# Hybrid decoder layer on eight cores: queries and keys transposed by DMA from blocks laid out by GpSimd, and two banks for the attention sums

### What does this kernel compute?

```python
mod = silu(c) @ w_ada + b_ada; sh1, sc1, gt1, sh2, sc2, gt2 = split(mod, 6)
hn = rms_norm(x, g_mix) * (1 + sc1) + sh1
mq, mk, mv, fq, fk, fv, f_logit = split(hn @ w_in)        # 3 x 512, 3 x 512, 8
# MoBA heads: QK-norm, rotary on 16 of 64 dims, blocks of 256 keys; a query keeps
# its top-3 past blocks by q . mean(k), plus its own block, causal
# FoX heads: QK-norm, s = q.k/8 + cum[q] - cum[k] with cum = cumsum(log_sigmoid(f_logit)), causal
o = concat([moba(mq, mk, mv), fox(fq, fk, fv, f_logit)])
x = x + gt1 * (o @ w_out)
hn = rms_norm(x, g_ffn) * (1 + sc2) + sh2
u = causal_depthwise_conv3(hn @ w_up) + conv_b            # 2 x 2816 channels
a, val = split(u, 2)
x = x + gt2 * ((silu(a) * val) @ w_down)
```

### What was edited?

Only head 0 keeps its transposes on TensorE. For heads 1 to 15 GpSimd copies the queries and the keys of the head from their slab into two staging blocks of 16 x 128 columns (zero beyond 72), and SyncE transposes each block by one DMA of 2048 columns into the double-buffered `qt` and `kt`. TensorE waits for these two transfers at a head's first slot. The bank that held transposes becomes a second bank for the attention sums, used in turn by the query chunks, and the rule that pushed some products into the next slot goes. The loads of w_out and the reload of x move from SyncE's queue to GpSimd's, between its copies; two of the three first loads of w_up wait for the last transposed blocks.

```diff
@@ sync_program
-        for pr in range(8):
-            if pr == 5:
-                e.wait_ge(qk_ps, 32)
-                for p_ in range(8):
-                    if p_ >= 2:
-                        e.wait_ge(wout_sb, p_ - 1)
-                    e.dma_start(out=stage[p_ % 2], in_=woutv[:, p_, :]).then_inc(wout_in[p_ % 2], 16)
-            if pr == 6:
-                e.wait_ge(wout_sb, 8)
-                for i in range(9):
-                    e.dma_start(out=x1[:, i, :], in_=x_t[i]).then_inc(x_in[i], 16)
-            if pr == 7:
-                e.wait_ge(qk_ps, 64)
-                for i in range(9, NT):
-                    e.dma_start(out=x1[:, i, :], in_=x_t[i]).then_inc(x_in[i], 16)
-            for c in range(4):
-                e.wait_ge(o_sb, 4 * (2 * pr + 1) + c + 1)
-                e.dma_start_transpose(out=oT[:, pr, c * 512:(c + 1) * 512]...).then_inc(oT_in[pr % 2][c], 16)
+        def out_T(pr, c):
+            e.wait_ge(o_sb, 4 * (2 * pr + 1) + c + 1)
+            e.dma_start_transpose(out=oT[:, pr, c * 512:(c + 1) * 512]...).then_inc(oT_in[pr % 2][c], 16)
+
+        def qk_T(hg, t_):
+            e.wait_ge(stg_sb[t_], hg)
+            if hg >= 3:
+                e.wait_ge(s_ps, SLOTS * (hg - 1))
+            e.dma_start_transpose(out=(qt, kt)[t_][hg % 2].rearrange("p (i t) -> p i t", i=NT),
+                                  in_=stg[t_].rearrange("p i w -> p (i w)")).then_inc(qkT_in[t_][hg % 2], 16)
+
+        for hg in range(16):
+            if hg < 15:
+                qk_T(hg + 1, 0)
+            if hg % 2 == 0 and hg > 0:
+                out_T(hg // 2 - 1, 3)
+            if hg < 15:
+                qk_T(hg + 1, 1)
+            if hg % 2 == 1:
+                for c in range(3):
+                    out_T(hg // 2, c)
+        out_T(7, 3)
@@ pool_program
-        for p_ in range(8):
-            e.wait_ge(wout_in[p_ % 2], 16 * (p_ // 2 + 1))
...
-            e.tensor_tensor(out=woutb[:, p_, :], in0=stage[p_ % 2], in1=gtb[:, 0:1024], op=ALU.mult).then_inc(wout_sb, 1)
-        for m in range(3):
+        e.wait_ge(pj_ps, NU)
+        e.dma_start(out=wupb[2], in_=wup_v[:, 2]).then_inc(wup_in[2], 16)
+        for t_ in range(2):
+            e.memset(stg[t_], 0.0).then_inc(k_pool, 1)
...
+        for hg in range(1, 16):
+            QS, KS, VS, W, h = head_cfg(hg)
+            if hg == 8:
+                e.wait_ge(cum_sb, 27)
+            for t_ in range(2):
+                if hg >= 2:
+                    e.wait_ge(qkT_in[t_][(hg - 1) % 2], 16 * nth(hg - 1))
+                e.tensor_copy(out=stg[t_][:, :, 0:W], in_=(QS, KS)[t_][:, :, h, 0:W]).then_inc(stg_sb[t_], 1)
+            if hg == 9:
+                e.wait_ge(stg_sb[0], 7)
+                load_wout(0)
+                load_wout(1)
+            elif 10 <= hg < 14:
+                for p_ in (2 * (hg - 10), 2 * (hg - 10) + 1):
...
+                    e.tensor_tensor(out=woutb[:, p_, :], in0=stage[p_ % 2], in1=gtb[:, 0:1024], op=ALU.mult).then_inc(wout_sb, 1)
+                    if p_ + 2 < 8:
+                        e.wait_ge(wout_sb, p_ + 1)
+                        load_wout(p_ + 2)
+            elif hg >= 14:
+                e.wait_ge(wout_sb, 8)
+                if hg == 15:
+                    e.wait_ge(stg_sb[0], 15)
+                    e.wait_ge(stg_sb[1], 15)
+                for i in (range(9) if hg == 14 else range(9, NT)):
+                    e.dma_start(out=x1[:, i, :], in_=x_t[i]).then_inc(x1_in[i], 16)
+        for m in range(2):
+            e.wait_ge(qkT_in[m][1], 16 * nth(15))
             e.dma_start(out=wupb[m], in_=wup_v[:, m]).then_inc(wup_in[m], 16)
@@ pe_program, the loop over slots
-                if s_ == 0:
-                    e.wait_ge(qk_sb, 4 * hg + 4)
+                if n == 0:
+                    e.wait_ge(qk_sb, 4)
+                elif s_ == 0:
+                    for t_ in range(2):
+                        e.wait_ge(qkT_in[t_][hg % 2], 16 * nth(hg))
...
-            if n in TJ:
-                e.wait_ge(qk_sb, t_before[n])
-                qk_transposes(*TJ[n])
...
-                    if opens and k >= 1:
-                        e.wait_ge(o_sb, k)
+                    if opens and k >= 2:
+                        e.wait_ge(o_sb, k - 1)
...
-                        last = e.matmul(pbank(6)[:, col:col + VW], ...)
+                        last = e.matmul(pbank(6 + k % 2)[:, col:col + VW], ...)
@@ act_program
             if n >= NPT:
-                e.wait_ge(pv_ps, n - NPT + 2)
+                e.wait_ge(pv_ps, n - NPT + 1)
@@ dve_program
-        def qk_evict(hg, grp):
...
-            e.tensor_copy(out=dstT[0:W, half * 1024:(half + 1) * 1024], in_=pbank_bf(7)[0:W, 0:1024]).then_inc(qk_sb, 1)
...
-                ob = pbank(6)[:, 0:4 * VW].rearrange("p (q d) -> p q d", q=4)
+                ob = pbank(6 + k % 2)[:, 0:4 * VW].rearrange("p (q d) -> p q d", q=4)
```

More of the change, by code:

```diff
@@ L164, in build_program @@
     assert B3.p <= slab_o
+    stg = [sb(t2_o + 4096 * q_, 2048, BF16).rearrange("p (i w) -> p i w", i=NT) for q_ in range(2)]
     OT_O = (LIMIT - 8 * T * 2) // 64 * 64
@@ L266, in build_program @@
             chunk_end[c_] = b_ // 2
-    PVJ = [[] for _ in range(NSL + 1)]
+    PVJ = [[] for _ in range(NSL)]
     for n in range(NSL):
-        s_ = n % SLOTS
-        ends = [c for c in range(4) if chunk_end[c] == s_]
         for b_ in range(2):
             o_ = b_ * 512
-            for (c, j) in HEAD_BANKS[2 * s_ + b_]:
-                later = bool(ends) and c > ends[0]
-                PVJ[n + 1 if later else n].append((n, o_, c, j))
+            for (c, j) in HEAD_BANKS[2 * (n % SLOTS) + b_]:
+                PVJ[n].append((n, o_, c, j))
                 o_ += min(512, 512 * (c + 1) - 128 * j)
-    assert not PVJ[NSL]
     first_job = {}
@@ L283, in build_program @@
             first_job.setdefault((n // SLOTS, job[2]), job)
[L285 to L291, removed]
     def span(c, j):
@@ L349, in build_program @@
     x_in = [S(f"x_in{i}") for i in range(NT)]
+    x1_in = [S(f"x1_in{i}") for i in range(NT)]
     ada_in = [S(f"ada_in{i}") for i in range(4)]
@@ L375, in build_program, with nth @@
     den_sb, o_sb = S("den_sb"), S("o_sb")
+    stg_sb = [S("stgq_sb"), S("stgk_sb")]
+    qkT_in = [[S(f"{t_}T_in{q_}") for q_ in range(2)] for t_ in "qk"]
     oT_in = [[S(f"oT_in{q_}{c}") for c in range(4)] for q_ in range(2)]
     wout_sb = S("wout_sb")
+    def nth(hg):
+        return (hg + 1) // 2
     yo_ps, x1_sb, h2A_sb, h2D_sb = S("yo_ps"), S("x1_sb"), S("h2A_sb"), S("h2D_sb")
@@ L395, in sync_program @@
         e.dma_start(out=gtb, in_=bcast_d).then_inc(gtb_in, 16)
-        for pr in range(8):
-            if pr == 5:
-                e.wait_ge(qk_ps, 32)
-                for p_ in range(8):
-                    if p_ >= 2:
-                        e.wait_ge(wout_sb, p_ - 1)
-                    e.dma_start(out=stage[p_ % 2], in_=woutv[:, p_, :]).then_inc(wout_in[p_ % 2], 16)
-            if pr == 6:
-                e.wait_ge(wout_sb, 8)
-                for i in range(9):
-                    e.dma_start(out=x1[:, i, :], in_=x_t[i]).then_inc(x_in[i], 16)
-            if pr == 7:
-                e.wait_ge(qk_ps, 64)
-                for i in range(9, NT):
-                    e.dma_start(out=x1[:, i, :], in_=x_t[i]).then_inc(x_in[i], 16)
-            for c in range(4):
-                e.wait_ge(o_sb, 4 * (2 * pr + 1) + c + 1)
-                e.dma_start_transpose(out=oT[:, pr, c * 512:(c + 1) * 512].rearrange("p (i t) -> p i t", i=4),
-                                      in_=oN[pr % 2][:, 4 * c:4 * c + 4, :].rearrange("p i d -> p (i d)")
-                                      ).then_inc(oT_in[pr % 2][c], 16)
+        def out_T(pr, c):
+            e.wait_ge(o_sb, 4 * (2 * pr + 1) + c + 1)
+            e.dma_start_transpose(out=oT[:, pr, c * 512:(c + 1) * 512].rearrange("p (i t) -> p i t", i=4),
+                                  in_=oN[pr % 2][:, 4 * c:4 * c + 4, :].rearrange("p i d -> p (i d)")
+                                  ).then_inc(oT_in[pr % 2][c], 16)
+        def qk_T(hg, t_):
[15 more added lines that the diff above has]
+        out_T(7, 3)
         for m in range(NM):
@@ L563, in pool_program @@
                         gain(n - 3)
-        for p_ in range(8):
-            e.wait_ge(wout_in[p_ % 2], 16 * (p_ // 2 + 1))
-            if p_ == 0:
-                e.wait_ge(pv_ps, 8 * SLOTS)
-                e.wait_ge(mod_sb, 12)
-            e.tensor_tensor(out=woutb[:, p_, :], in0=stage[p_ % 2], in1=gtb[:, 0:1024], op=ALU.mult).then_inc(wout_sb, 1)
-        for m in range(3):
+        e.wait_ge(pj_ps, NU)
+        e.dma_start(out=wupb[2], in_=wup_v[:, 2]).then_inc(wup_in[2], 16)
+        for t_ in range(2):
+            e.memset(stg[t_], 0.0).then_inc(k_pool, 1)
@@ new lines, in pool_program, with load_wout @@
+        e.wait_ge(k_pool, 17)
+        e.wait_ge(rope_sb, 32)
+        e.wait_ge(gain_sb, 32)
+        e.wait_ge(gate_sb, 32)
+        e.wait_ge(pj_free_d, 64)
```

(27 more changed lines are left out.)

### Where does the old version spend its time?

One profiled execution on the slowest core, in us unless ns is written; L12 is line 12 of the kernel. 1 busy time (PEld: TensorE's weight loads), 2 busy tenths in 40 slices (PEclk: granted clock), 3 DMA queues, 4 the chain that ended last, 5 costly groups with the idle time before them and its releaser, 6 DMA issues.

```text
span 1082.0 us, 21826 instructions; the slowest of 8 cores (1072.4 to 1082.0 us)
## 1 busy us (share of the span) xinstructions
PE 1010.1 (93%) x7646; PEld 543.4 (50%) x7646; DVE 633.4 (59%) x969; ACT 566.7 (52%) x762; POOL 243.6 (23%) x288
## 2 busy tenths in 40 slices
PE   0599999999899999999999989999999999999998
PEld 0345555444667666666555534444444444444443
DVE  1467334677453323323155669994797649875985
ACT  3377334444899999999744535430345104411530
POOL 1124456423000000340000024430133103320330
PEclk9999999999899999999699989999999999999999
DMA  8974447402011110486500034320142203320315
GB/s 236 288 195 121 78 80 118 79 1 40 2 22 22 22 17 18 109 163 171 151 7 1 1 78 92 67 40 18 44 116 37 39 1 88 70 39 1 78 75 237
DMA packets 35081, 82.75 MB, mean 76 GB/s; under 512 B 19488, under 2 KB 19488, under 8 KB 32544
## 3 DMA queue, kind: packets, MB, share of 16 engines
q1 hardware_dynamic: 29648, 55.13, 17.0%
q0 software_dynamic: 5328, 26.23, 14.8%
HBM read 94.99 MB, written 8.39 MB: 96 GB/s over the span
## 4 chain that ended last, share of the span: by engine, by line
PE 77%; DVE 9%; issue 6%; DMA 4%; ACT 2%; SPq 1%; DVEq 0%; ACTq 0%
PE psum L589 67%; PE psum L760 7%; DVE arena L1219 5%; DMA arena<-w_ada 4%; DVE arena L961 2%; PE psum L612 2%; PE psum L638 1%; PE psum L804 1%; ACT arena L916 1%; ACT arena L884 1%; DVE arena L1038 0%; DVE arena L1166 0%; DVE arena L1210 0%; PE psum L702 0%; ACT arena L857 0%
## 5 line engine op out<-in xcount | busy, mean ns | idle before, releaser
L589 PE MATMUL psum<-arena 128*128 128x512 bf16 (+9 forms) x4638 | 903.4, 345 | 59.1 <-DVE arena L1010 38.2
L589 PEld LDWEIGHTS psum<-arena 128*128 128x128 bf16 (+3 forms) x4638 | 390.7, 99 | 462.9 <-issue 90.7
L916 ACT ACTIVATE arena<-psum 128x1024 bf16<-128x1024 f32 x272 | 252.9, 1077 | 11.2 <-PE psum L589 9.9
L1219 DVE SCALAR_TENSOR_TENSOR arena<-psum,arena 128x1023 f32<-128x1023 f32 (+1 forms) x176 | 224.6, 1279 | 32.7 <-ACT arena L953 22.6
L961 DVE TENSOR_TENSOR arena<-psum,arena 128x1024 f32<-128x1024 f32 (+7 forms) x254 | 174.1, 701 | 111.1 <-PE psum L589 94.6
L583 POOL TENSOR_TENSOR arena<-arena 128x1024 bf16<-128x1024 f32 x44 | 107.9, 2453 | 448.7 <-ACT arena L919 238.9
L953 ACT ACTIVATE arena<-psum,arena 128x1024 f32<-128x1024 f32 x88 | 105.8, 1202 | 84.7 <-PE psum L589 69.7
L760 PEld LDWEIGHTS psum<-arena 128*128 128x128 bf16 x2176 | 100.0, 99 | 52.4 <-issue 18.9
L760 PE MATMUL psum<-arena 128*128 128x65 bf16 x2176 | 113.9, 196 | 7.1 <-DVE arena L961 5.8
L952 ACT ACTIVATE arena<-psum 128x2 f32<-128x2 f32 x44 | 7.6, 172 | 184.8 <-PE psum L589 179.5
L1166 DVE RECIPROCAL arena<-psum 128x4 f32<-128x4 f32 x64 | 11.7, 183 | 150.2 <-PE psum L760 150.0
(11 more groups left out here) (89 smaller groups left out, 385.4 us busy)
## 6 DMA issues: line engine op xcount, KB each, us to landing
arena<-x SPq DMA_DIRECT2D x32, 512.0 KB, 12.7
arena<-w_up POOLq DMA_DIRECT2D x22, 512.0 KB, 5.2
arena<-w_down SPq DMA_DIRECT2D x22, 512.0 KB, 3.7
arena<-w_ada SPq DMA_DIRECT2D x4, 2048.0 KB, 31.3
arena<-w_ada POOLq DMA_DIRECT2D x8, 1024.0 KB, 10.6
out<-arena SPq DMA_DIRECT2D x15, 512.0 KB, 2.7
arena<-w_in POOLq DMA_DIRECT2D x6, 1024.0 KB, 11.3
arena<-w_out SPq DMA_DIRECT2D x8, 512.0 KB, 4.0
```

The source lines that it names most:

```text
L589: return e.matmul(out, lhsT=lhsT, rhs=rhs, start=start, stop=stop)
L916: e.activation(out=pt[n % NPT], in_=psum[:, ((n + 2) % 3) * 1024:((n + 2) % 3) * 1024 + 1024], func=AF.Exp).then_inc(p_sb, 1)
L1219: return e.scalar_tensor_tensor(out=cbuf[:, c_lo:c_hi], in0=src, scalar=cw[:, q_, ch:ch + 1], in1=cbuf[:, c_lo:c_hi], op0=ALU.mult, op1=AL ...
```

### How fast was the old version?

| what | value |
|---|---|
| time before, median of 3 runs | 1079.32 us (1076.16 to 1100.35) |
| the profiled execution: its own time | 1083.49 us |
| its span on the slowest core (core 3) | 1082.0 us; the eight cores 1072.4 to 1082.0 us |
| mean granted TensorE clock, core 3 | 0.979 (the eight cores 0.979 to 0.987) |
| busy: TensorE, VectorE, ScalarE, GpSimd | 1010.1, 633.4, 566.7, 243.6 us |
| exponentials, L916 on ScalarE | 272, 252.9 us busy, 11.2 us idle before them |
| query and key transposes, L612 on TensorE | 512, 40.2 us busy |
| their evictions, L1156 on VectorE | 60, 41.2 us busy |
| products with V, L760 on TensorE | 2176, 113.9 us busy; idle before them 7.1 us, 5.8 of it until VectorE |

### What was predicted before the run?

The prediction took ScalarE's exponentials to bound the attention stage. From 1079 us it took 4 for gaps, added 50 for TensorE's low clock and 5 for delayed blocks: 1130 us, range 1066 to 1172.

### Faster or slower?

New time over old: 1.0179, so slower.

The changed kernel takes 1100.17 us (median) against 1080.5 us before; the ratio is 1.0179, with a 95% interval of 1.0149 to 1.0208: slower by about 19 us.

The account below looks back on a forecast made before the run.

Parts of the forecast that it names:

- What bounds the stage: Attention stage: ScalarE's exponentials bound it, so removing transposes saves at most the gaps, 16 x 0.22 = 4 us, and some start-up waits.
- The clock: Attention heads without transposes: TensorE at 0.50 costs 6.3 us a head, 100 us for all 16; half taken, +50 us.
- the fear: Attention stage: without transposes every head becomes like the last one, where core 3's TensorE fell to 0.50 and stayed.
- The landing time of the blocks: Two transposed blocks a head: 20 us if landing scales with size, missing 15.9 us; about 12 us if only issue scales.
- +5 us: Last attention heads: loads of x can delay the transposed blocks on the DMA; estimated at 5 us.

### Why was the prediction wrong?

**Main cause.** The change puts transposes on which the next head depends onto the DMA engines, beside the 16 reloads of x (512 KB each) in heads 12 to 14. There, on core 5, a block takes a median of 14.1 us and up to 19.6 us to land instead of 4.6 us; TensorE waits for it, its clock falls to 0.50 with the wait, and the last two heads run at the low clock, in part on most cores and throughout on two. Shown by the run that only moved these reloads behind the last transposed block: its ratio to the kernel before is 0.9993 (0.9961 to 1.0026), with a median of 1081.27 us, where the changed kernel has 1.0179 and 1100.17 us.

**What bounds the stage: right.** The prediction held that the exponentials on ScalarE bound it and that at most the gap of 0.22 us a head, 4 us in all, could be saved. A head went from 15.9 to 15.6 us, so 13 heads gave about 4 us. The 40.2 us of transposes taken from TensorE and the evictions taken from VectorE brought nothing more, because ScalarE was busy in all 180 us of the stretch from 300 to 480 us on core 5.

**The clock: the step that failed.** The prediction was 1079 - 4 + 50 + 5 = 1130 us, and the +50 us was the clock. It saw that the last head, the only one without transposes, ran at 0.50 on one core, took the missing transposes by themselves for the cause, and charged half of the stage with it. That core 0 had 1.00 in the same head spoke against it already. After the change the granted clock was 1.00 from 330 to 480 us on all eight cores with no transposes on TensorE: the term was nothing there. A low clock came only at the start of the stage and, after a wait, in the last two heads; start, waits and clock together cost the 19 us. What the lighter work does is make a fall last: on core 5, after a wait that left TensorE busy for 1.57 us of 6, the clock stayed at 0.50 for 42 us, with TensorE busy for 23.63 of the first 24; with 8 matmuls added in four slots of every head it was back about 6 us after the last wait. So there was a true part in the fear: with the reloads moved, one core of the profiled execution, which is not among those of the ratio, still stayed at 0.50 for 54 us after a stop of 1.73 us. The Trainium skill, page "TensorE: Matmul & The Clock Gate", section "Part 1: The HAM clock gate (the "warmup" mystery)", says that the throttled state is the default and "activity releases the throttle"; the trace agrees for the fall after the wait, but busy time alone did not release it here.

**The landing time of the blocks: the size was asked rightly, the load beside it was not.** Feared was that a block of four times the size takes four times as long. It takes 4.6 us against 2.5 us, and two of them fit a head of 15.6 us. The reloads of x were in the sum as +5 us, too little: on core 5 the wait for blocks and the low clock after it made the last two heads 48.3 us long instead of about 31, so 17 us. The row was at hand, 11.4 us at most for the small transposes: before the change nothing waited for them. That the range still held the measured time is luck in part, since a clock term that was far too large stood beside a load term that was too small. The Trainium skill, page "DMA: Bandwidth & Descriptors", section "Issuing engines are not separate DMA queues", says that DMAs from different engines run on the same 16 engines and interleave. That agrees: the reloads came from GpSimd's queue, the transposes from SyncE's, and the transposes were still delayed beside them.

**How much is wait and how much clock.** With the reloads left in place and matmuls added in all heads, the time is 1092.61 us, ratio 1.0104 (1.0061 to 1.0147). So bringing the clock back, at the start and in the late heads together, wins about 8 of the 19 us by the ratios, and the 11 that stay come with the wait, which then grows to 17.1 us on core 5. The two can't simply be added: a slow head 14 hides a part of the next wait.

**Left open.** The added matmuls also shorten the start of the stage: the clock from 276 to 294 us on core 5 was 0.87 before, 0.56 after the change, and 0.72 without and 0.81 with added matmuls once the reloads were late (0.50 to 0.80 and 0.81 to 1.00 on the eight cores). The ratios put it and the falls on single cores together at about 2.5 us, with overlapping intervals. What the second bank for the sums is worth was not measured by itself; on core 5 TensorE's 28 waits for VectorE before its products, 7.2 us in all from 300 to 570 us, are gone with it. What made TensorE stop for 1.73 us where the profile shows no wait is open. Why, in the kernel before, some cores fell to 0.50 in the last head and others did not, isn't settled.

### What carries over to other kernels?

Before moving an operation from a compute engine to the DMA engines, look at what else the DMA engines carry at its latest occurrence, not at its mean landing time: here TensorE never waited for the 26 transfers of heads 1 to 13, and the four of the last two heads, with the low clock after them, made most of the 19 us, until loads that could wait were put behind them. When the engine that is relieved is not the bound, the gain is only the gaps of the one that is, while a new wait can cost twice, once as itself and once as the clock after it.

### What did the hardware show that was not expected?

TensorE's granted clock can stay at 0.50 for 42 us while the engine is busy nearly all the time (23.63 of 24 us) with the matmuls of the attention, 128 x 65 and 70 x 512; the same attention held 1.00 for 180 us when it was there before. A stop of 1.73 us came before a low stretch of 54 us (52.86 us of it busy). A DMA transpose of four times the columns landed in 1.8 times the time (a median of 4.6 us on core 5, against 2.5 us for the small ones before), and in 14.1 us beside loads of 512 KB.
